# Gathered sample keys by a table of row groups, and two query rows loaded earlier

**Profiler page.** The page is one execution under the profiler, slowest core; times in us unless marked ns, Lnnn a source line. Parts: engine busy times, 40 slices in busy tenths (PEclk is TensorE's granted clock), DMA queues, the critical chain, the costliest instruction groups (busy, mean ns, idle before and its releaser), DMA issues. The chain is left out here.

```text
span 1150.0 us, 13462 instructions
## 1 busy us (share of the span) xinstructions
PE 1013.4 (88%) x4687; PEld 538.2 (47%) x4687; DVE 774.1 (67%) x1552; ACT 486.4 (42%) x856; POOL 264.9 (23%) x271
## 2 busy tenths in 40 slices
PE   2998988899999998999999946768887998799997
PEld 2776333344444444444445534445564552544442
DVE  4312477568988998989994549998978683732222
ACT  5212364338787876035546335655552220300000
POOL 0001000000000000015333268865541876000000
PEclk9899999999999998999999958898999999789999
DMA  8200302403131312042011478644449766512210
GB/s 286 78 5 18 142 10 85 158 10 113 38 113 41 109 47 94 1 158 110 36 41 59 97 267 233 176 141 130 126 113 324 211 208 202 207 53 74 79 47 30
DMA packets 67224, 128.46 MB, mean 112 GB/s; under 512 B 10372, under 2 KB 28220, under 8 KB 66644
## 3 DMA queue, kind: packets, MB, share of 16 engines
q1 hardware_dynamic: 55636, 85.31, 22.1%
q0 software_dynamic: 11520, 42.29, 12.3%
HBM read 103.23 MB, written 24.35 MB: 111 GB/s over the span
## 5 line engine op out<-in xcount | busy, mean ns | idle before, releaser
L825 PE MATMUL ps<-WA,hT 128*128 128x512 f32 x448 | 193.3, 593 | 0.3 <-ACTq L1069 0.3
L1340 DVE TENSOR_SCALAR_CACHE_REDUCE R<-scores,bracket 128x512 f16<-128x512 f32 (+4 forms) x160 | 151.9, 1009 | 1.1
L825 PEld LDWEIGHTS ps<-WA,hT 128*128 128x128 f32 x448 | 84.8, 190 | 106.2 <-issue 106.2
L639 POOL TENSOR_TENSOR WK<-WK,pt 128x512 f16<-128x512 f16 x32 | 48.1, 1517 | 355.8 <-DVE WK L1384 355.8
L1084 ACT ACTIVATE XB<-XB,bracket 32x4100 f16<-32x4100 f32 x32 | 118.7, 3709 | 13.4 <-DVE bracket L1335 13.4
L876 PE MATMUL ps<-hT,WA 128*128 128x512 f32 x256 | 115.2, 606 | 0.0
L876 PEld LDWEIGHTS ps<-hT,WA 128*128 128x128 f32 x256 | 48.5, 194 | 58.8 <-issue 58.6
L1697 POOL DMA_INDIRECT hT<-in_cache_v,row_index x64 | 67.8, 1059 | 29.7 <-issue 14.5
L1697 POOL DMA_INDIRECT hT<-in_cache_k,row_index x64 | 68.0, 1063 | 10.6 <-issue 9.0
L704 PE MATMUL ps<-WA,hT 128*128 128x296 f32 x256 | 66.7, 421 | 0.0
L2365 DVE TENSOR_SCALAR rope_sb<-rope_sb 128x1 f32<-128x1 f32 (+2 forms) x11 | 1.7, 153 | 96.2 <-ACT R L2131 94.8
(11 more groups left out here) (390 smaller groups left out, 1765.9 us busy)
## 6 DMA issues: line engine op xcount, KB each, us to landing
WA<-in_w_in SPq DMA_DIRECT2D x7, 2048.0 KB, 8.4
XB<-in_x_prompt SPq DMA_DIRECT2D x16, 512.0 KB, 6.9
QIT<-out_proj SPq DMA_DIRECT2D x32, 256.0 KB, 4.0
out_proj<-QIT SPq DMA_DIRECT2D x28, 256.0 KB, 2.0
XB<-out_proj SPq DMA_DIRECT2D x6, 1024.0 KB, 9.7
xbc_t<-R SPq DMA_DIRECT2D x8, 528.0 KB, 2.9
out_y_prompt<-R SPq DMA_DIRECT2D x8, 512.0 KB, 2.9
XB<-xbc_t SPq DMA_DIRECT2D x1, 2560.0 KB, 12.5
```

The lines of the kernel that those rows point to most:

```text
L639: nc.gpsimd.tensor_tensor(OBV[par][:, 1, :, :].rearrange("p c (b t) -> p c b t", t=TD), OB[par].rearrange("p c (b t) -> p c b t", t=TD), p ...
L825: ins = pe.matmul(ps[0:m, n % 3, :], hT[:, k, t * P:t * P + m], W[:, buf, k, :], start=(k == 0), stop=(k == KT - 1))
L1340: V.tensor_scalar(junk[:, offs[n]:offs[n] + L], SC[:, offs[n]:offs[n] + L], mid[:, k:k + 1], None, ALU.is_ge, ALU.add, accum_out=cnt[:, k: ...
```

**Timings so far.**

- time, median of 3 (lowest to highest): 1145.26 us (1144.72 to 1146.21)
- the profiled execution's own time: 1151.84 us
- its span: 1150.0 us
- busy in the span: TensorE, VectorE, ScalarE, GpSimd: 1013.4, 774.1, 486.4, 264.9 us
- mean granted TensorE clock: 0.942
- multiplications of keys by query rows (line 2169): 64, 57.1 us
- sums over heads (line 2173): 64, 40.5 us
- mask, sign and maximum of the prompt's scores (line 2246): 64, 45.9 us

**Computes.**

```python
def sample_attention(q, k_new, v_new, qi, wi, ki_new, layer, cache_k, cache_v, cache_kidx, page_table, rel_bias):
    ...
    sc = index_scores(qi, wi, ki_all, q_pos, k_pos)
    _, sel = lax.top_k(sc, n_top)                      # 256 positions per sample row
    ...
    ksel = jnp.where(in_past, cache_k[layer, phys, off], k_new[bi, nidx])
    vsel = jnp.where(in_past, cache_v[layer, phys, off], v_new[bi, nidx])
    return attend_selected(q, ksel, vsel, q_pos, sel, rel_bias)

def attend_selected(q, ksel, vsel, q_pos, sel_pos, rel_bias):
    ...
    logits = jnp.einsum('bthd,btkhd->bthk', q, ksel) * (HEAD_DIM ** -0.5) + bias
    probs = jax.nn.softmax(jnp.where(valid, logits, -jnp.inf), axis=-1)
    return jnp.einsum('bthk,btkhd->bthd', probs, vsel)
```

**Modification.** Two tables replace the fixed two tiles a pass. `KEY_TILES` says how many gathered tiles VectorE takes in each of the 32 passes (1 to 3, together 64), and `GATHERS` says after which unit GpSimd issues each gather. The multiplication and the sum are interleaved tile by tile. Rows 0 and 1 of the queries are loaded at the end of the z projection, in the stage before.

```diff
--- before.py
+++ after.py
@@ -409,6 +409,7 @@
         s_k_T = sem("s_k_T")
         s_k_T_out = sem("s_k_T_out")
         s_q_nat = sem("s_q_nat")
+        s_first_q = sem("s_first_q")
         s_gates_T = sem("s_gates_T")
         s_near = sem("s_near")
         s_near_T = sem("s_near_T")
@@ -454,7 +455,6 @@
         NA = len(AUNITS)
 
 
-        NP = NA // 2
         PFILLS = [0]
         for n, h in AUNITS:
             PFILLS.append(PFILLS[-1] + (n + 4) // 4 + (h == H - 1))
@@ -473,6 +473,15 @@
         STEPS.append((STEPS[-1][1], KT * EARLY))
         ENDS = [[t for t in range(EARLY) if a < KT * (t + 1) <= b] for a, b in STEPS]
         QBANK = (4, 6, 7, 7, 7, 7, 7, 7)
+        NP = NA // 2
+        KEY_TILES = [1, 1, 1, 1, 1, 2, 1, 2] + [2] * 12 + [2, 2, 2, 3] + [2, 3] * 2 + [2, 3, 3, 3]
+        KEY_FIRST = [sum(KEY_TILES[0:p]) for p in range(len(KEY_TILES) + 1)]
+        GATHERS = [[u] if u < NG else [] for u in range(NA)]
+        for n in range(NG, 2 * NS):
+            step = min(p for p in range(NP) if KEY_FIRST[p + 1] > n - NG) + 1
+            slot = [u for u in (2 * step, 2 * step + 1) if u < NA]
+            if slot:
+                GATHERS[min(slot, key=lambda u: len(GATHERS[u]))].append(n)
         BIAS_STEPS = range(14, 30, 2)
         ACT_BLOCKS = NT
 
@@ -606,6 +615,8 @@
                         sp.dma_start(o["conv_prompt"][0, 0], tailT[29:32, :]).then_inc(s_tails_stored, 16)
                         for b in range(BD):
                             sp.dma_start(o["conv_sample"][0, b], stailT[TD * b + 1:TD * b + TD, :]).then_inc(s_tails_stored, 16)
+                        for q in range(2):
+                            sp.dma_start(qbc[q], proj[0, SEQ + q:SEQ + q + 1, :].to_broadcast([P, AW])).then_inc(s_first_q, 16)
 
                 for n in range(3):
                     sp.wait_ge(s_stage_stored[n], 16 * (STORES[n] + 3))
@@ -615,6 +626,7 @@
                 sp.wait_ge(s_idx, 32)
                 sp.wait_ge(s_tails_stored, 16 * (BD + 1))
                 sp.wait_ge(s_q_nat, 32)
+                sp.wait_ge(s_first_q, 32)
 
             @block.gpsimd
             def _(pool):
@@ -1600,7 +1612,6 @@
                 v_tiles, g_tiles = (proj[a, 0:SEQ, :].rearrange("(t p) n -> p t n", p=P) for a in (2, 3))
                 sp.dma_start(XB[:, 2048:4096].rearrange("p (t n) -> p t n", t=4), v_tiles[:, 0:4, :]).then_inc(s_v_nat[0], 16)
                 sp.dma_start(ghalf[0], g_tiles[:, 0:4, :]).then_inc(s_gate_in[0], 16)
-                sp.dma_start(qbc[0], proj[0, SEQ:SEQ + 1, :].to_broadcast([P, AW])).then_inc(s_q_row[0], 16)
                 sp.dma_start(vs_nat, proj[2, SEQ:ROWS, :]).then_inc(s_vs_in, 16)
                 sp.wait_ge(s_q_T, 4)
                 sp.dma_start(XB[:, 0:2048].rearrange("p (t n) -> p t n", t=4), v_tiles[:, 4:8, :]).then_inc(s_v_nat[1], 16)
@@ -1614,7 +1625,7 @@
                 for q in range(1, NS):
                     if q >= 2:
                         sp.wait_ge(s_G_used, 2 * (q - 1))
-                    sp.dma_start(qbc[q % 2], proj[0, SEQ + q:SEQ + q + 1, :].to_broadcast([P, AW])).then_inc(s_q_row[q % 2], 16)
+                        sp.dma_start(qbc[q % 2], proj[0, SEQ + q:SEQ + q + 1, :].to_broadcast([P, AW])).then_inc(s_q_row[q % 2], 16)
                     if q == 7:
                         sp.wait_ge(s_q_T, 8)
                         sp.dma_start(ghalf[1], g_tiles[:, 4:8, :]).then_inc(s_gate_in[1], 16)
@@ -1708,10 +1719,10 @@
                     nc.gpsimd.tensor_tensor(MB[par][:, fw:L], SC[:, offs[n] + fw:offs[n] + L],
                                             near[:, h, 2 * P - nw:2 * P], ALU.add).then_inc(s_mask_bias, 1)
 
-                    for tile in (2 * u, 2 * u + 1) if u < 4 else (NG + u - 4,):
+                    for tile in GATHERS[u]:
                         gather(tile)
 
-                for tile in range(NG + NA - 4, 2 * NS + NG):
+                for tile in range(sum(len(a) for a in GATHERS), 2 * NS + NG):
                     gather(tile)
                 for n in range(NT):
                     pool.wait_ge(s_chunk_out, 2 * n + 1)
@@ -2158,19 +2169,25 @@
                     for j, q in enumerate(quad(k)):
                         V.tensor_scalar(OHn[j], iotab, slot31[:, q:q + 1], None, ALU.is_equal).then_inc(s_last_hot, 1)
 
-                def key_logits(q):
-
-                    dve.wait_ge(s_q_row[q % 2], 16 * (q // 2 + 1))
-                    if q:
-                        dve.wait_ge(s_key_sums, 2 * q)
-                    for half in range(2):
-                        n = 2 * q + half
+                def key_logits(first, end):
+
+                    for n in range(first, end):
+                        q, half = n // 2, n % 2
+                        if half == 0 and q >= 2:
+                            dve.wait_ge(s_q_row[q % 2], 16 * (q // 2))
                         dve.wait_ge(s_G[n % NG], 16 * (n // NG + 1))
+                        if n >= 2:
+                            dve.wait_ge(s_key_sums, n - 1)
                         V.tensor_tensor(prod[half], G[n % NG], qbc[q % 2], ALU.mult).then_inc(s_G_used, 1)
-                    for half in range(2):
-                        dve.wait_ge(s_G_used, 2 * q + half + 1)
-                        col = (half * NS + q) * H
-                        V.tensor_reduce(Lsb[:, col:col + H], prod[half].rearrange("p (h d) -> p h d", h=H), X_AXIS, ALU.add).then_inc(s_key_sums, 1)
+                        if n > first:
+                            key_sum(n - 1)
+                    key_sum(end - 1)
+
+                def key_sum(n):
+
+                    dve.wait_ge(s_G_used, n + 1)
+                    col = (n % 2 * NS + n // 2) * H
+                    V.tensor_reduce(Lsb[:, col:col + H], prod[n % 2].rearrange("p (h d) -> p h d", h=H), X_AXIS, ALU.add).then_inc(s_key_sums, 1)
 
                 def own_columns(grp):
 
@@ -2254,8 +2271,8 @@
                         finish_block((p - 5) // 4)
                     if p + 1 in BIAS_STEPS:
                         last_hot(BIAS_STEPS.index(p + 1))
-                    if p < NS:
-                        key_logits(p)
+                    if p < NP:
+                        key_logits(KEY_FIRST[p], KEY_FIRST[p + 1])
                     if p == NS:
                         scale_logits()
                 dve.wait_ge(s_exp, NA)
```

**Effect.** About level: a run takes 0.42% less time than it did.

Over 20 runs of each kernel the changed one took 0.9958 times the time of the kernel before, with a 95% interval of 0.9942 to 0.9974: 0.42% less, or 4.8 us of the 1145.26 us that the forecast started from (3.0 to 6.6 us). The medians of these runs are 1142.49 us after and 1148.41 us before; the kernel before came out higher than in its first three runs, so the ratio is what counts.

What follows compares the result with a forecast made beforehand. Limits change along the attention: query-row loads first, VectorE in the middle, TensorE in the widest block. The terms -7.5 - 6 + 5, about -8 us, gave 1137 us, between 1131 and 1143.5 us.

Steps and rivals of the forecast that it cites:

- the start: Start of prompt attention: with query rows 0 and 1 already there, 7 to 8 us of VectorE's 11.6 us wait saved.
- the first gather: First key pass: waits only for its gather, median landing 6.7 us; an estimated 4 of the 11.6 us remain.
- the second: Passes 0 to 7: 10 tiles instead of 16 move 9.6 us of VectorE work out, counted as 6 us saved.
- the next limit: Passes 0 to 7: TensorE at the low clock, the exponentials and the late gate load will then set these passes.
- The third term: Passes 20 to 31: 30 tiles instead of 24 bring back 9.6 us; uneven VectorE slack about 10 us; 5 us given back.

**Why the prediction was right about the side and wrong about the size.**

The forecast was 1137 us, 8 us less than 1145.26 us, as a sum of three terms: 7.5 us saved at the start of the attention, 6 us saved in its narrow passes, 5 us given back in its wide ones (8.5 us, called 8). The time fell by 0.42%, 4.8 us. Below, a pass is two heads of one block of 128 queries, and a tile is 128 gathered key rows, which VectorE multiplies by their query row and sums.

**The main cause is the start, as forecast.** In the kernel before, VectorE lost 11.6 us waiting for the first two query rows, which were loaded behind the value and gate loads:

```profile
675.37 1.29 DVE L2169 TENSOR_TENSOR XB<-hT,QIT 128x512 f32<-128x512 f32 x2 [8.81 <-DMA QIT<-out_proj]
...
681.07 1.29 DVE L2169 TENSOR_TENSOR XB<-hT,QIT 128x512 f32<-128x512 f32 x2 [2.80 <-DMA QIT<-out_proj]
```

With only these two loads moved into the stage before, the kernel took 0.9933 of its time (0.9908 to 0.9957), a gain at least as large as that of the whole change (0.9942 to 0.9974). Pass 2 then came 6.2 us earlier, and 8.3 us earlier in the changed kernel, against 7.5 us forecast. The trace of the changed kernel shows what is left, the first gather, and 4 us were estimated for it:

```profile
662.53 0.29 DVE L2263 CUSTOM_DVE_ANT_0 R<-ps,R 128x128 f32<-128x128 f32 x1
...
667.19 0.69 DVE L2181 TENSOR_TENSOR XB<-hT,QIT 128x512 f32<-128x512 f32 x1 [4.37 <-DMA hT<-in_cache_k,row_index]
...
669.71 0.29 DVE L2263 CUSTOM_DVE_ANT_0 R<-ps,R 128x128 f32<-128x128 f32 x1 [0.90 <-issue]
...
674.16 0.29 DVE L2263 CUSTOM_DVE_ANT_0 R<-ps,R 128x128 f32<-128x128 f32 x1 [2.54 <-issue]
...
678.61 0.29 DVE L2263 CUSTOM_DVE_ANT_0 R<-ps,R 128x128 f32<-128x128 f32 x1 [2.55 <-issue]
```

**The step that failed is the second: "passes 0 to 7 take 10 tiles instead of 16 ... so I count 6 us".** Together with the start it should have put pass 8 some 13.5 us earlier. Pass 8 came 5.2 us earlier (39.7 us into the attention, against 44.9), and with only the two loads moved it came 3.7 us earlier: so all the rest of the change brought 1.5 us by pass 8, not 6. Pass 2 had been 8.3 us earlier; then passes 2 to 7, with 8 tiles instead of 12, took 27.2 us instead of 24.0. (With only the loads moved they took 26.5 us, for another reason: VectorE waited 2.35 us for the third query row.) The last two lines above show one reason: the second maximum of a pass waits 2.5 us. GpSimd's timeline at that place says for what:

```profile
671.34 0.95 POOL L1708 DMA_INDIRECT hT<-in_cache_k,row_index  x1 [0.16 <-issue]
672.60 0.95 POOL L1708 DMA_INDIRECT hT<-in_cache_k,row_index  x1 [0.30 <-issue]
673.57 0.46 POOL L1719 TENSOR_TENSOR R<-scores,WK 128x128 f32<-128x128 f32 x1
```

Two gathers, then the mask (line 1719), then at 674.16 us the maximum. In the kernel before all of the first eight gathers had been issued while VectorE stood waiting for its row, until 675.37 us; the last two:

```profile
671.89 0.95 POOL L1697 DMA_INDIRECT hT<-in_cache_k,row_index  x1 [0.16 <-issue]
673.15 0.95 POOL L1697 DMA_INDIRECT hT<-in_cache_k,row_index  x1 [0.31 <-issue]
```

ScalarE's timeline has the other block beside it, the gate of the first half:

```profile
675.65 1.28 ACT L2063 ACT_TABLE_LOAD   x1
676.95 1.91 ACT L2063 ACTIVATE XB<-XB 128x2048 f32<-128x2048 f32 x1
678.88 1.28 ACT L2048 ACT_TABLE_LOAD   x1
```

These are 4.5 us from 675.65 to 680.17 us in which no exponential can run. In the kernel before the same 4.5 us cost nothing: with the Silu left out its passes 2 to 7 took 24.0 us, as with it. The Trainium skill, "ScalarE: Activation LUTs", section "What ACT_TABLE_LOAD costs", gives about 1283 ns for a table load whatever the set; the 1.28 us here agree.

Taking these limits away one at a time showed that they lie side by side. With the masks ahead of the gathers from pass 1 on the passes took 26.7 us, without the Silu of the first gate half 27.1, with the first eight gathers issued up front 25.0, and with the last two together 23.3. So VectorE was the limit of these passes in the kernel before (busy for 23.6 of 24.0 us), which came to them late, with two tiles in each and the first eight gathers already issued; with one tile in most of them it was not (16.6 of 27.2 us). The forecast named the low clock, the exponentials and the gate load as the next limit, but priced them at 3.6 us of the 9.6 moved, and left out that GpSimd's gathers would move into these passes. The low clock did not set the 27 us: the changed kernel took 27.2 us at a granted clock of 0.70, and with the two rows loaded at their old place 27.1 us at 0.63. What sets the last 23.3 us was not tried.

Passes 8 to 11, with two tiles in each, became 1.4 us longer too: VectorE was the limit there (busy for 17.3 of 17.6 us before, 18.5 of 19.0 after), and its eight multiplications grew from 948 to 1070 ns. With only the loads moved they took 1066 ns; why is not shown.

**The third term was right in sign, and about right in size once the clock is taken out.** From pass 23 on, 18 tiles became 24. The changed kernel took 72.3 us there, the kernel before 69.5, and three kernels with its tile counts (the early rows alone; two tiles in each pass; two tiles with the first gathers up front) took 65.3, 64.2 and 65.8 us. These are single executions, and falls of the granted clock lie in them: the kernel before lost 2.5 us in one pass of 10.6 us where the three had 8.1, and the changed kernel 3.3 us in two passes (9.0 and 14.6 us) that took 7.4 and 13.0 us in its copy without the Silu, where the clock stayed at 1.00 in both. Two tiles in each pass ran at 1.00 throughout; of the 8.1 us to the changed kernel 3.3 go with these two falls, and 4.8 are left, against 5 forecast. Whether three tiles in a pass make the clock fall more often is not shown.

The chain of waits of the changed kernel (start, us, what) runs through such passes on VectorE: from the end of one maximum, over page marks and three tiles, to the next maximum at 801.25 us. GpSimd's gather in it ended just as VectorE did.

```profile
796.69 0.78 DVE QIT L2170 x4
797.47 1.20 DVE XB L2181 x2
798.67 0.61 DVE QIT L2190
...
799.37 0.70 DVE XB L2181
...
800.33 0.92 POOL hT L1708
801.25 1.00 DVE R L2263
```

**One term was missing.** Passes 12 to 22, two tiles in both kernels, became 6.7 us shorter. They took 60.6 to 63.4 us in all six timed kernels that had the changed order of multiplications and gathers, and 67.1 us with the early rows alone, 67.3 us before and 68.7 us before without the Silu. Before and after, that stretch (start:end, length, busy time of TensorE matmul, weight load, VectorE, ScalarE and GpSimd, then granted clock, DMA share, GB/s):

```profile
725.10:792.43 67.33, 53.04 (x444) 35.10 (x446) 59.13 (x119) 34.57 (x84) 44.98 (x51) 0.86 0.52 146
```

```profile
717.48:778.10 60.62, 48.42 (x444) 32.50 (x446) 57.16 (x119) 33.88 (x82) 44.87 (x51) 0.94 0.53 159
```

VectorE's own work became 2.0 us shorter: the page marks fell from 8.2 to 6.5 us and the 22 multiplications from 18.1 to 17.2 us, while other work grew a little. The other 4.7 us are waits that VectorE no longer had, for scores (7.6 us before, 2.3 after), and TensorE's same 444 matmuls took 4.6 us less at the higher clock. So the greater part went with the clock; what raised it is not shown. Nor is it shown that the clock alone did it: with the table and the first gathers up front the stretch took 62.3 us at 0.89.

The multiplications became shorter because fewer of them ran beside a mask, or its copy, on GpSimd (30 of all 64 before, 19 after; more on this in the last section). A gather that refills the ring now often starts just when a multiplication has ended, and the mask behind it in GpSimd's order later still, where before a mask ran beside a multiplication. An example from the narrow passes; before, in VectorE's timeline:

```profile
686.97 2.21 DVE L2169 TENSOR_TENSOR XB<-hT,QIT 128x512 f32<-128x512 f32 x2
```

and GpSimd's at the same time:

```profile
687.28 0.73 POOL L1708 TENSOR_TENSOR R<-scores,WK 128x256 f32<-128x256 f32 x1
688.18 1.23 POOL L1697 DMA_INDIRECT hT<-in_cache_k,row_index  x1 [0.16 <-issue]
```

After, on VectorE and then on GpSimd:

```profile
688.20 1.29 DVE L2181 TENSOR_TENSOR XB<-hT,QIT 128x512 f32<-128x512 f32 x2
```

```profile
689.15 1.16 POOL L1708 DMA_INDIRECT hT<-in_cache_k,row_index  x1 [1.01 <-DVE XB L2181]
690.33 0.74 POOL L1719 TENSOR_TENSOR R<-scores,WK 128x256 f32<-128x256 f32 x1
```

Two multiplications took 2.21 us beside GpSimd's mask and gather and 1.29 ahead of them. All 64 kept VectorE busy for 57.1 us before and 49.8 after, but 5.5 of these 7.3 us lie in passes 2 to 7, where 12 multiplications became 8 (11.6 and 6.1 us). The runs do not tell the interleaving from the later gathers, which always came together.

**What the table itself is worth: nothing that could be measured.** With two tiles in each pass and all else as changed, the kernel took 0.9962 (0.9937 to 0.9986). The table and its order without the early rows took 0.9962 as well (0.9939 to 0.9985), with 7.4 us of waiting for the first rows instead of 11.6 and with the shorter middle. The parts overlap and do not add up. The intervals of these kernels overlap too, so the runs do not rank them.

So in the one profiled execution the sum of the attention (7.7 us less) is near the 8 us of the forecast by luck, as its terms are others: -8.3 up to pass 2, +3.1 and +1.4 to pass 12, -6.7, +2.8. The timed gain is 4.8 us, at most 6.6.

**What to carry to other kernels.**

Before counting work moved off a busy engine as time, look for what that engine's work had been covering: a 4.5 us block on ScalarE and a queue of gathers on GpSimd came to light as soon as VectorE had less to do, side by side, so that the passes lost 0.1 us without the one, 2.2 without the other, and 3.9 without both. A load that the first step needs is best issued in the stage before, ahead of the large loads of the next one; here that alone was enough for the gain. Work added where another engine is the limit costs time, spare time or not, if it stands in a chain with that engine: six more tiles of 1.6 us cost about 5 us here. And before a difference between two traces is put down to the change, look at the granted clock of the stretch in both.

**What the runs showed of the hardware.**

Multiplications with both inputs in SBUF were stretched by GpSimd's masks, sums over one input were not. In the kernel before (shortest, median, longest ns of 64):

```profile
L2169 DVE TENSOR_TENSOR XB<-hT,QIT x64: 674/684/1996, 675.4 to 851.6; 128x512 f32<-128x512 f32 x64
```

```profile
L2173 DVE TENSOR_REDUCE QIT<-XB x64: 666/671/679, 676.6 to 852.8; 128x8 f32<-128x512 f32 x64
```

The Trainium skill, "SBUF — State Buffer", section "Who interferes with whom", says that a VectorE instruction with two SBUF inputs contends with a GpSimd instruction that reads SBUF, and one with a single input does not. The trace agrees. By start and end times, 30 of these 64 multiplications ran beside a mask, or the copy ahead of it, on GpSimd; they took 1212 ns in the mean and 1996 at worst. The other 34 took 674 to 747 ns, though 30 of them ran beside the issue of a gather, so the gathers did not stretch them. The sums beside a mask took 666 to 677 ns.

The same work of TensorE took longer where the granted clock fell. From pass 23 to the end the same 569 matmuls are listed; first with two tiles in each pass, then the changed kernel (start:end, length, busy time of TensorE matmul, weight load, VectorE, ScalarE and GpSimd, then granted clock, DMA share, GB/s).

```profile
791.71:855.93 64.22, 55.71 (x569) 39.63 (x570) 52.55 (x95) 40.08 (x79) 34.61 (x39) 1.00 0.47 130
```

```profile
778.10:850.39 72.29, 59.01 (x569) 41.73 (x570) 59.73 (x107) 39.89 (x79) 41.75 (x45) 0.95 0.50 152
```

TensorE is busy for 55.7 us at a granted clock of 1.00 (2.4 GHz throughout) and 59.0 us at a mean of 0.95, and was 63.2 us at 0.89 with the masks ahead of the gathers. So TensorE's own instructions are 3.3 us longer in the second line. Its clock was at 1.2 GHz (granted 0.50) from 790.2 to 793.6 us and from 841.4 to 844.8 us there. In the 5.3 us before the first of these falls TensorE had been busy for 2.37 us; in the same 5.3 us of the pass of the changed kernel without the Silu it was busy for 2.38 us, and the clock stayed at 1.00. So these traces do not show what made it fall.
